# Attention scheduled by pairs of groups: values, two transpositions, two scores, two projection pieces

**Trace summary.** One profiled execution on the slowest core, in us unless ns is written; L12 is line 12 of the kernel. 1 busy time (PEld: TensorE's weight loads), 2 busy tenths in 40 slices (PEclk: granted clock), 3 DMA queues, 4 the chain that ended last, 5 costly groups with the idle time before them and its releaser, 6 DMA issues.

```text
span 1184.2 us, 19482 instructions
## 1 busy us (share of the span) xinstructions
PE 1154.7 (98%) x7368; PEld 1017.7 (86%) x7368; DVE 827.8 (70%) x1374; ACT 581.8 (49%) x1120; POOL 678.4 (57%) x382
## 2 busy tenths in 40 slices
PE   7999999989999999999999999999899999999997
PEld 6887778779999999888888777787899999998886
DVE  7777856788888887512587778388788888863107
ACT  3457764345555555433044777532555555554310
POOL 6665853346766765555264756631666777755530
PEclk9999999999999999999999999999999999999999
DMA  6321213313333332343132212331333333325311
GB/s 226 90 74 53 90 53 109 107 36 107 108 108 108 108 107 73 125 160 128 54 86 75 72 37 73 125 105 38 105 88 101 102 106 107 107 80 175 120 54 71
DMA packets 121787, 113.93 MB, mean 96 GB/s; under 512 B 6752, under 2 KB 97888, under 8 KB 121696
## 3 DMA queue, kind: packets, MB, share of 16 engines
q1 hardware_dynamic: 121696, 112.71, 31.4%
HBM read 110.60 MB, written 2.10 MB: 95 GB/s over the span
## 4 chain that ended last, share of the span: by engine, by line
PE 70%; DVE 15%; DVEq 6%; ACT 5%; issue 2%; POOL 1%; DMA 1%; SPq 0%; ACTq 0%
PE ps L1546 14%; PE ps L1548 14%; PE ps L1547 14%; PE ps L1817 6%; PE ps L1819 6%; PE ps L1818 6%; DVE ps L1387 5%; DVEq L1386 3%; PE ps L1711 3%; PE ps L1697 3%; DVE w_lo L1395 2%; ACT w_hi L822 2%; PE ps L1685 1%; DVE late L1321 1%; DVE x L1324 1%
## 5 line engine op out<-in xcount | busy, mean ns | idle before, releaser
L648 POOL TENSOR_TENSOR w_lo<-raw,w_hi 128x1024 fp32r<-128x1024 f32 x100 | 240.7, 2412 | 120.4 <-ACT w_hi L797 120.3
L1817 PE MATMUL ps<-xt_hi,w_hi 128*128 128x256 f32 x704 | 199.4, 283 | 1.5 <-POOL w_lo L736 1.5
L1818 PE MATMUL ps<-xt_lo,w_hi 128*128 128x256 f32 x704 | 199.2, 283 | 0.0
L1819 PE MATMUL ps<-xt_hi,w_lo 128*128 128x256 f32 x704 | 199.2, 283 | 0.0
L1546 PE MATMUL ps<-w_hi,stat 128*128 128x512 f32 x480 | 187.8, 391 | 0.0
L1548 PE MATMUL ps<-w_hi,stat 128*128 128x512 f32 x480 | 187.0, 390 | 0.0
L1547 PE MATMUL ps<-w_lo,stat 128*128 128x512 f32 x480 | 187.0, 390 | 0.0
L1817 PE MATMUL ps<-stat,w_hi 128*128 128x256 f32 x528 | 150.1, 284 | 6.9 <-ACT w_hi_f L840 6.2
L1546 PE MATMUL ps<-w_hi,xt_hi 128*128 128x512 f32 x352 | 141.7, 402 | 9.1 <-DVE late L1313 6.1
L1818 PE MATMUL ps<-stat,w_hi 128*128 128x256 f32 x528 | 149.4, 283 | 0.0
L1819 PE MATMUL ps<-stat,w_lo 128*128 128x256 f32 x528 | 149.3, 283 | 0.0
(11 more groups left out here) (170 smaller groups left out, 2551.5 us busy)
## 6 DMA issues: line engine op xcount, KB each, us to landing
stat_f<-in_w_up_dram SPq DMA_DIRECT2D x44, 512.0 KB, 5.0
raw<-in_w_up_dram SPq DMA_DIRECT2D x44, 512.0 KB, 4.6
raw<-in_w_down_dram SPq DMA_DIRECT2D x44, 512.0 KB, 3.5
raw<-in_w_in_dram SPq DMA_DIRECT2D x22, 512.0 KB, 3.6
raw<-in_w_out_dram SPq DMA_DIRECT2D x16, 512.0 KB, 3.6
raw<-in_w_ple_gate_dram SPq DMA_DIRECT2D x16, 512.0 KB, 3.7
scratch<-in_ln_g_dram SPq DMA_DIRECT2D x5, 512.0 KB, 4.5
scratch<-in_ln_b_dram SPq DMA_DIRECT2D x5, 512.0 KB, 6.0
```

Source lines behind the costliest of these rows:

```text
L648: pool.tensor_tensor(w_lo[:, n, :], raw[:, b, :], w_hi[:, n, :].bitcast(F32), ALU.subtract).then_inc(w_split.sem, 1)
L1817: pe.matmul(out, a[0], b[0], start=opens, stop=False, skip_group_check=True)
L1818: pe.matmul(out, a[0], b[1], start=False, stop=False, skip_group_check=True)
L1819: ins = pe.matmul(out, a[1], b[0], start=False, stop=k == 3, skip_group_check=True)
```

**Starting point.**

| What | Value |
|---|---|
| time, median of 3 runs | 1187.88 us (1187.62 to 1190.44) |
| profiled execution, its own time | 1185.97 us |
| its span in the profile | 1184.2 us |
| TensorE matmul busy (PE) | 1154.7 us, 98% of the span |
| VectorE busy (DVE) | 827.8 us, 70% |
| ScalarE busy (ACT) | 581.8 us, 49% |
| GpSimd busy (POOL) | 678.4 us, 57% |
| granted TensorE clock, mean | 0.999 of full speed |
| chain that ended last, shares by engine | PE 70%, DVE 15%, DVE queue 6%, ACT 5% |

**Task.**

```python
def hybrid_mixer(x, w_in, ...):
    h = x @ w_in
    qa, ka, va, qb, kb, vb = split(h)              # 8 query heads and 2 key/value heads in each half
    oa = global_axial_attention(qa, ka, va, ...)   # normalised, rotated q and k; softmax over all 256 keys
    ob = window_sink_attention(qb, kb, vb, ...)    # rotated q and k; |i - j| <= 128; a sink in the softmax
    o = concat([rms_norm(oa, out_gain_a), rms_norm(ob, out_gain_b)])
    return o @ w_out

def encoder_trunk(x, p, ...):
    x = layer_norm(x, ln0_g, ln0_b)
    for i in range(2):
        x = layer_norm(ALPHA * x + hybrid_mixer(x, ...), ln1_g[i], ln1_b[i])
        ffn = conv_glu(x, w_up[i], conv_w[i], conv_b[i], w_down[i])
        gate = sigmoid(x @ w_ple_gate[i] + b_ple_gate[i])
        x = layer_norm(ALPHA * x + ffn + gate * (p[i] @ w_ple[i]), ln2_g[i], ln2_b[i])
```

**Change tried.** The loops over 32 groups become loops over 16 pairs of groups on TensorE, ScalarE and VectorE. On TensorE, one turn before was: scores of a group, a piece of projection, in odd turns a product with the values, and the transposition of the group three turns earlier. One turn after is: the product with the values of an earlier pair, the transpositions of the two groups of the pair before last, the scores of the two groups of this pair, a piece of projection, single steps (sums of squares, transposed queries and keys), and a second piece of projection. The transposition of the probabilities of a pair now comes two pairs after its scores. ScalarE and VectorE follow with the copies of the transposed probabilities, exponentials, maxima and denominators in the order of pairs. The preparations of some weight tiles (`body_hi`, `body_lo`) move by one group, and the wait ahead of `outb_half` asks for each bank's own release.

```diff
--- before.py
+++ after.py
@@ -100,31 +100,37 @@
             steps += [("scores", 0), ("rot", *divmod(n - 1, TT))]
         else:
             steps.append(("rot", *divmod(n - 1, TT)))
-    for g in range(GROUPS + 4):
+    def part(g):
+        if g == 0:
+            return [("win_part", 0), ("win_part", 1)]
+        if g < 15:
+            return [("win_part", g + 1)]
+        if g < 31:
+            return [("outa_part", g - 15)]
+        if g < 33:
+            return [("outb_half", g - 31)]
+        return [("ple", 0, g - 33)]
+
+    for g in range(0, GROUPS + 4, 2):
+        if g >= 6:
+            steps.append(("pv", (g - 6) // 2))
+        if g >= 4:
+            steps += [("probs_t", g - 4), ("probs_t", g - 3)]
         if 0 < g < GROUPS:
             steps.append(("scores", g))
-        if g == 0:
-            steps += [("win_part", 0), ("win_part", 1)]
-        elif g < 15:
-            steps.append(("win_part", g + 1))
-        elif g < 31:
-            steps.append(("outa_part", g - 15))
-        elif g < 33:
-            steps.append(("outb_half", g - 31))
-        else:
-            steps.append(("ple", 0, g - 33))
-        if g >= 5 and g % 2:
-            steps.append(("pv", (g - 5) // 2))
-        if 3 <= g < GROUPS + 3:
-            steps.append(("probs_t", g - 3))
+        if g < GROUPS:
+            steps.append(("scores", g + 1))
+        steps += part(g)
         if g in (14, 22, 30):
             steps.append(("sumsq", (g - 14) // 8))
-        if g == 1:
+        if g == 0:
             steps.append(("rot", 1, 3))
-        if g in (7, 11, 15, 19):
-            steps.append(("rot", 2, (g - 7) // 4))
-        if g in (25, 27):
-            steps.append(("p_t", (g - 25) // 2))
+        if g in (6, 10, 14, 18):
+            steps.append(("rot", 2, (g - 6) // 4))
+        if g in (24, 26):
+            steps.append(("p_t", (g - 24) // 2))
+        steps += part(g + 1)
+    steps.append(("pv", 15))
     steps += [("ple", 0, 3), ("ple", 1, 0), ("ple", 1, 1), ("sumsq", 3), ("ple", 1, 2), ("ple", 1, 3), ("outb", 1),
               ("outb", 2), ("norm1", 0), ("outb", 3), ("norm1", 1), ("gate", 0, 0), ("norm1", 2), ("gate", 0, 1),
               ("norm1", 3)]
@@ -713,10 +719,10 @@
                     normalise(g)
                     if g in (2, 4, 6, 8):
                         body_lo(12 + (g - 2) // 2)
-                    if g in (17, 18, 21, 22):
-                        body_lo(16 + (g - 17) // 4 * 2 + (g - 17) % 4)
-                    if g in (29, 30):
-                        body_lo(20 + g - 29)
+                    if g in (17, 19, 21, 23):
+                        body_lo(16 + (g - 17) // 2)
+                    if g in (29, 31):
+                        body_lo(20 + (g - 29) // 2)
                 for b in range(1, 4):
                     squares_sum(3, b)
                 body_lo(22)
@@ -961,33 +967,35 @@
                             norm_hi(n + 2, tr_full.at(layer, TR["norm_in", n + 2] + 1))
                         else:
                             qkt_evac(*divmod(n - 1, TT))
-                for g in range(GROUPS + 4):
-
-                    if g in (34, 35):
-                        ple_evac(0, g - 34)
-                    if g == 2:
+                for g in range(0, GROUPS + 6, 2):
+                    if g in (4, 8, 12, 16):
+                        win(2, g // 4 - 1)
+                    if g >= 6:
+                        heads_hi((g - 6) // 2)
+                    if 4 <= g < GROUPS + 4:
+                        probs_evac(g - 3)
+                    if g < GROUPS:
+                        exps(g)
+                    if g == 0:
                         qkt_evac(1, 3)
-                    if g in (8, 12, 16, 20):
-                        qkt_evac(2, (g - 8) // 4)
-                    if g in (3, 7, 11, 15):
-                        win(2, (g - 3) // 4)
-                    if g in (26, 28):
-                        k = (g - 26) // 2
+                    if g in (6, 10, 14, 18):
+                        qkt_evac(2, (g - 6) // 4)
+                    if g in (24, 26):
+                        k = (g - 24) // 2
                         act.wait_ge(tr_full.sem, tr_full.at(layer, TR["p_t", k] + 1))
                         act.activation(xt_hi[:, k, :], ps[:, TRB + TR["p_t", k] % 2, :], ACT.Copy,
                                        scale=0.5).then_inc(p_hi.sem, 1)
-                    if 3 <= g < GROUPS + 3 and g % 2 == 0:
-                        probs_evac(g - 3)
                     if g < GROUPS:
-                        exps(g)
-                    if g >= 5 and g % 2:
-                        heads_hi((g - 5) // 2)
+                        exps(g + 1)
                     if g in (2, 4, 6, 8):
                         body_hi(12 + (g - 2) // 2)
-                    if g in (17, 18, 21, 22):
-                        body_hi(16 + (g - 17) // 4 * 2 + (g - 17) % 4)
-                    if g in (29, 30):
-                        body_hi(20 + g - 29)
+                    if g in (16, 18, 20, 22):
+                        body_hi(16 + (g - 16) // 2)
+                    if g in (28, 30):
+                        body_hi(20 + (g - 28) // 2)
+                    if g == GROUPS + 2:
+                        ple_evac(0, 0)
+                        ple_evac(0, 1)
                 ple_evac(0, 2)
                 ple_evac(0, 3)
                 body_hi(22)
@@ -1425,32 +1433,34 @@
                             norm_lo(3, xt_hi_done.at(layer, 3))
                         if n >= 2:
                             qkt_lo(*divmod(n - 1, TT))
-                for g in range(GROUPS + 4):
+                for g in range(0, GROUPS + 6, 2):
+                    if 2 <= g <= GROUPS:
+                        denominators(g - 1)
+                    if g in (4, 8, 12, 16):
+                        rotate(2, g // 4 - 1)
+                    if 18 <= g <= GROUPS:
+                        outa(*divmod((g - 18) // 2, 2))
+                    if 4 <= g < GROUPS + 4:
+                        probs_evac(g - 4)
+                    if g >= 6:
+                        heads_lo((g - 6) // 2)
                     if 0 < g < GROUPS:
                         maxima(g)
-                    if g == 2:
+                    if g < GROUPS:
+                        maxima(g + 1)
+                        denominators(g)
+                    if g == 0:
                         qkt_lo(1, 3)
-                    if g in (15, 23, 31):
-                        mean_squares((g - 15) // 8)
-                    if g in (8, 12, 16, 20):
-                        qkt_lo(2, (g - 8) // 4)
-                    if 0 < g <= GROUPS:
-                        denominators(g - 1)
-                    if 16 <= g < 32 and g % 2 == 0:
-                        outa(*divmod((g - 16) // 2, 2))
-                    if g >= 6 and g % 2 == 0:
-                        heads_lo((g - 6) // 2)
-                    if g in (26, 28):
-                        k = (g - 26) // 2
+                    if g in (14, 22, 30):
+                        mean_squares((g - 14) // 8)
+                    if g in (6, 10, 14, 18):
+                        qkt_lo(2, (g - 6) // 4)
+                    if g in (24, 26):
+                        k = (g - 24) // 2
                         dve.wait_ge(p_hi.sem, p_hi.at(layer, k + 1))
                         dve.scalar_tensor_tensor(out=xt_lo[:, k, :], in0=ps[:, TRB + TR["p_t", k] % 2, :], scalar=0.5,
                                                  in1=xt_hi[:, k, :].bitcast(F32), op0=ALU.mult,
                                                  op1=ALU.subtract).then_inc(p_split.sem, 1)
-                    if 3 <= g < GROUPS + 3 and g % 2:
-                        probs_evac(g - 3)
-                    if g in (3, 7, 11, 15):
-                        rotate(2, (g - 3) // 4)
-                heads_lo(15)
                 outb(0, lambda: mean_squares(3))
                 outb(1)
                 norm_lo(0, xt_hi_done.at(layer, 5), layer)
@@ -1738,7 +1748,7 @@
                         n = step[1]
                         if n == 0:
                             pe.wait_ge(ot_split.sem, ot_split.at(layer, 12))
-                            pe.wait_ge(outa_free.sem, outa_free.at(layer, 8))
+                        pe.wait_ge(outa_free.sem, outa_free.at(layer, 7 + n))
                         for q in range(2):
                             ins = out_quarter(1, 0, n, q, OUTB_BANK[0] + n)
                             signal(ins, outb_full, n and q, 0)
```

**Estimate beforehand.** The prediction took TensorE to bound the kernel in attention, busy 19.95 of 20 us. Its sum was 1187.9 - 0.3 (regrouped passages) + 1.6 (weight tile) + 0.8 (transposition bank) = 1190.0 us, range 1185.5 to 1196.0.

**After the run.** Change in run time: +0.65%.

The changed kernel takes 1196.05 us (median of 6 runs, 1194.08 to 1197.82) against 1187.75 us for the kernel before. The ratio is 1.0065, 95% interval 1.0046 to 1.0084: it is slower by 0.65%, or 7.7 us by that ratio (the medians differ by 8.3 us).

The account below looks back on a forecast made before the run.

Parts of the forecast that it names:

- the two costs that were summed: TensorE waits in attention: late weight tile, 1.6 us in two layers, and transposition bank freed by VectorE, 0.8 us.
- The regrouped stream: TensorE's passages between transpositions and scores: 0.09 us saved, 0.08 given back per pair; -0.3 us over 32 pairs.
- The bank of the transpositions: Pairs with transposed queries: VectorE frees the bank close to when TensorE wants it; 0.1 us in 8 places, 0.8 us.
- The late weight tile: Second half's first output piece: last tile's low part comes behind group 31's normalisation; TensorE waits 0.8 us per layer, 1.6 us.
- The rival: VectorE's 8 late-key rotations, ahead of probability copies and maxima, hold TensorE 1 us each: about 1197 us; slower overall 0.33.

Follow-up runs that it names:

- all rotations last: Against the changed kernel: transposed queries and keys copied and split earlier, mean squares ahead of the split, all four late rotations at their pair's end; 1197.83 us, ratio 1.0094.

**Why the prediction was right about part of the mechanism and wrong about the sizes.**

The forecast was 1190.0 us with a range up to 1196.0, no change as the likeliest case and slower with a chance of 0.33. Measured were 1196.05 us against 1187.75, slower by 0.65%: at the upper end of the range to within 0.05 us, on the side that was not the likeliest. That the range reached so far is partly luck: of the two costs that were summed, one did not appear, the other was six times as large, and a third was not foreseen.

**The main cause.** TensorE, which waited for no other engine in attention before, loses 3.8 us per layer, 7.6 of the 7.7 us, waiting for work that stands too far back in the in-order queues of ScalarE and VectorE. 2.4 us of it per layer is one PSUM bank: the transposed queries and keys occupy it until ScalarE has copied and VectorE has split them, and the second transposition of the next pair needs it. 1.4 us per layer falls in the first pairs. With the copies and splits moved ahead in those two queues, and three rotations moved to the end of their pair, the way from the first to the sixteenth product with the values took 91.4 us with TensorE's grouped stream untouched, against 94.0 after the change and 91.5 before it, and the ratio to the kernel before fell from 1.0065 to 1.0013; with a piece of projection put back between the scores of groups 2 and 3 as well it was 1.0009 (0.9999 to 1.0019).

**The regrouped stream, forecast at -0.3 us in all: right.** The reckoning said that a passage from transpositions to transpositions costs what a passage to scores saves. A pair without single steps took 5.73 us after the change and 5.75 before it.

**The bank of the transpositions, forecast at 0.1 us in 8 places: right mechanism, wrong size.** It was three places in each layer with 0.7, 1.05 and 0.85 us; against before that is 2.4 us per layer, since the rest of the way is 0.2 us shorter, and 4.9 in all, six times the term. The step that failed is the estimate that VectorE frees the bank "close to when TensorE wants it": it counted VectorE's busy time and did not follow the chain. A weight tile on ScalarE delayed the copy of the heads (the products with the values), that delayed VectorE's low part of the heads, behind which the maxima stood, behind these the exponentials on ScalarE, behind these the copy of the keys, and behind that VectorE's split. VectorE was idle twice on the way, 0.93 and 0.75 us. So VectorE's busy time (17.0 of 20 us in the forecast's row) hid a chain of seven steps across two queues, each in order. It is read from the trace; of its links only the place of the copy and the split was changed alone: with them ahead of the exponentials and the denominators all three waits were gone, and 1.45 us of the 2.4 came back per layer. The Trainium skill, "Trainium Architecture — The Big Picture", section "Inside one NeuronCore", says that each engine has its own instruction stream and that engines meet only through semaphores; the trace agrees, with the 0.93 us that the maxima stood ready behind an instruction that was not. An earlier producer did not help: with the keys transposed 1.4 us earlier in three of the four pairs, ScalarE took the first of them 2.4 us after they were there, and the way through the pairs stayed at 93.9 us (one run).

**The first pairs: not foreseen, 2.7 us in all.** The scores of group 3 need the bank that the exponentials of group 1 leave, and these ended 7.8 us after the first scores in both kernels. Before the change TensorE came there just then, at 7.9 us, with four pieces of projection done and no wait; after it, it waited there, again until 7.9 us, with three done, since the scores of groups 2 and 3 now come together. A piece takes 1.4 us, and 1.36 us per layer is the loss. Taking those turns apart alone gained 0.4 us there and lost 0.9 behind it, since VectorE's rotation stood ahead of the next maxima; with the rotation behind them the same edit gained 0.8 us per layer.

**The late weight tile, forecast at 0.8 us per layer: did not happen.** The mechanism is there, the low part now runs behind the normalisation of the last group, as the timeline of GpSimd shows; but TensorE came to the tile at 172.96 us and it was done at 172.74 (170.35 + 2.39). The forecast had TensorE there 2.6 us into its pair; it was 3.35 us (172.96 - 169.61), for six matmuls of the same piece come first.

```profile
169.35 1.04 POOL L684 TENSOR_TENSOR hbuf<-hbuf,den 128x512 f32<-128x512 f32 x1
170.35 2.39 POOL L654 TENSOR_TENSOR w_lo<-raw,w_hi 128x1024 fp32r<-128x1024 f32 x1
```

```profile
169.61 1.08 PE L1721 MATMUL ps<-late,hbuf 128*64 128x256 f32 x8
...
172.96 0.40 PE L1556 MATMUL ps<-w_hi,stat 128*128 128x512 f32 x1
```

**The rival, rotations ahead of the maxima holding TensorE 1 us each, 1197 us: near in time, and in cause a step further back than it said.** No wait of TensorE in the changed kernel ends with one of these rotations. But each of the three chains to the bank goes back to one: on VectorE the maxima stood behind it, and the exponentials ahead of the weight tile waited 2.96, 2.73 and 2.47 us for them. Behind the remaining one of these rotations the exponentials waited 2.73 us too, but no weight tile followed, and TensorE did not wait for the bank. With the copies and splits of the keys moved ahead and the rotations left, the three waits were gone and TensorE waited 0.7 us in one pair per layer for exponentials. No run moved the rotations alone, so their share of the 2.4 us is open.

**What to carry to other kernels.**

When a stream on the engine that bounds the kernel is regrouped, list for each buffer that it reuses who frees it, and follow that release back through the queues of the other engines instruction by instruction: a busy share below 100% says nothing about when one instruction gets its turn. Price a wait by distances between starts, not by the idle column alone: where the trace listed 0.53 us, the start came 0.69 us late (1.18 between two starts in place of 0.49): the row ahead is listed until 94.60 (93.94 + 0.66), while the next could have started at 94.43. And take waits away together: removing one of several on the same queues moved TensorE into the next.

**What the runs showed of the hardware.**

One long wait of TensorE can cost more than its length. With all rotations last it waited 3.4 us for one of them in the first layer, until 122.77 us, and from 124 to 128 us the granted clock was 0.57 of full speed on average (busy time by stretch, granted clock third from the end):

```profile
120.00:124.00 4.00, 1.23 (x5) 1.05 (x6) 3.42 (x11) 2.17 (x8) 1.77 (x2) 1.00 0.02 4
124.00:128.00 4.00, 4.00 (x20) 2.42 (x19) 0.49 (x1) 0.84 (x2) 3.35 (x3) 0.57 0.11 12
128.00:132.00 4.00, 4.00 (x25) 3.29 (x23) 2.43 (x11) 1.71 (x5) 0.00 (x0) 1.00 0.33 119
```

The pair with the wait took 3.8 us more than the same pair without it (9.53 against 5.74), and the pair behind it, which waits for nothing in the view of waits, 1.3 us more (7.69 against 6.39). The Trainium skill, "TensorE: Matmul & The Clock Gate", section "What's actually happening", tells of two clock levels, 1.2 and 2.4 GHz; the trace agrees, with 0.50 from 125 to 127 us, the lower level, and 1.00 from 128 us. It does not happen each time: in the second layer of the same execution the same wait of 3.4 us left the clock at 1.00, and the pair behind it took 6.21 us. In the run that also put a piece of projection between the scores of groups 2 and 3, the clock fell to 0.50 in both layers. The short waits of the changed kernel, 0.4 to 0.9 us, left it at 1.00.
